# Four half-projections among the modulation rows, and a table of step distances per head pair

**Profile.** How to read it: one execution, slowest core, us unless ns; L and a number is a source line. 1 busy time by engine, 2 the same in 40 slices (tenths; PEclk the granted TensorE clock), 3 DMA queues, 4 the chain that set the end, 5 groups by cost and what they waited for, 6 DMA issues and landing times.

```text
span 1677.5 us, 25060 instructions
## 1 busy us (share of the span) xinstructions
PE 1561.3 (93%) x9287; PEld 1304.3 (78%) x9287; DVE 1033.3 (62%) x1436; ACT 774.2 (46%) x1044; POOL 231.3 (14%) x236
## 2 busy tenths in 40 slices
PE   4778999898989999999998999999999999999997
PEld 0357888787878888989876788888888888888785
DVE  1245888989796858575565644444444444777553
ACT  5446353434354655556444644444444444343342
POOL 2000232323232333235200000000000000000000
PEclk9899999998999999999999999999999999999999
DMA  9984645555555445554365566666666666888553
GB/s 358 400 307 155 199 132 201 179 185 167 185 191 163 139 152 181 161 192 158 126 204 148 160 191 189 188 188 188 188 195 190 188 188 200 320 310 314 199 187 113
DMA packets 182785, 334.58 MB, mean 199 GB/s; under 512 B 14706, under 2 KB 80354, under 8 KB 181793
## 3 DMA queue, kind: packets, MB, share of 16 engines
q1 hardware_dynamic: 182002, 330.89, 61.1%
q0 software_dynamic: 688, 2.39, 0.5%
HBM read 331.15 MB, written 2.10 MB: 199 GB/s over the span
## 4 chain that ended last, share of the span: by engine, by line
PE 74%; DVE 12%; DMA 6%; issue 4%; ACT 2%; POOL 1%; SPq 0%; DVEq 0%; ACTq 0%; POOLq 0%
PE PS L1739 61%; DMA first<-in_w_mod_dram 5%; DVE cacc L1597 3%; DVE w_lo L1315 3%; PE PS L1949 2%; DVE sil L1425 2%; PE PS L2042 2%; PE PS L1997 1%; PE PS L1745 1%; PE PS L1939 1%; PE PS L1897 1%; PE PS L1832 1%; PE PS L1962 1%; DVE gh L1483 1%; DMA raw<-in_w_in_dram 1%
## 5 line engine op out<-in xcount | busy, mean ns | idle before, releaser
L886 ACT ACTIVATE w_hi<-raw 128x1024 fp32r<-128x1024 f32 x426 | 447.3, 1056 | 527.5 <-PE PS L1739 445.6
L1282 DVE TENSOR_TENSOR w_lo<-raw,w_hi 128x1024 fp32r<-128x1024 f32 x264 | 323.0, 1225 | 324.4 <-ACT w_hi L886 324.3
L1739 PE MATMUL PS<-w_hi,h_hi 128*128 128x512 f32 x704 | 275.5, 391 | 1.2 <-DVE h_lo L1337 1.2
L1739 PE MATMUL PS<-w_hi,h_lo 128*128 128x512 f32 x704 | 274.8, 390 | 0.0
L1739 PE MATMUL PS<-w_lo,h_hi 128*128 128x512 f32 x704 | 274.5, 390 | 0.0
L1315 DVE TENSOR_TENSOR w_lo<-raw,w_hi 128x1024 fp32r<-128x1024 f32 x162 | 201.3, 1251 | 73.7 <-ACT w_hi L886 73.5
L1739 PE MATMUL PS<-h_hi,w_hi 128*128 128x256 f32 (+1 forms) x784 | 239.0, 305 | 1.8 <-DVE ub L1577 1.8
L1739 PE MATMUL PS<-h_lo,w_hi 128*128 128x256 f32 (+1 forms) x784 | 222.4, 284 | 0.0
L1739 PE MATMUL PS<-h_hi,w_lo 128*128 128x256 f32 (+1 forms) x784 | 222.4, 284 | 0.0
L1739 PEld LDWEIGHTS PS<-h_hi,w_hi 128*128 128x128 f32 (+1 forms) x784 | 149.9, 191 | 36.4 <-issue 29.6
L1739 PEld LDWEIGHTS PS<-w_hi,h_hi 128*128 128x128 f32 x704 | 132.6, 188 | 28.7 <-DVE h_lo L1337 1.4
(11 more groups left out here) (318 smaller groups left out, 2384.0 us busy)
## 6 DMA issues: line engine op xcount, KB each, us to landing
raw<-in_w_in_dram SPq DMA_DIRECT2D x128, 512.0 KB, 3.9
raw<-in_w_mod_dram SPq DMA_DIRECT2D x96, 512.0 KB, 5.0
raw<-in_w_gate_dram SPq DMA_DIRECT2D x88, 512.0 KB, 3.7
raw<-in_w_up_dram SPq DMA_DIRECT2D x88, 512.0 KB, 3.7
raw<-in_w_down_dram SPq DMA_DIRECT2D x88, 512.0 KB, 4.2
first<-in_w_mod_dram SPq DMA_DIRECT2D x64, 512.0 KB, 9.3
raw<-in_w_out_dram SPq DMA_DIRECT2D x32, 512.0 KB, 4.2
gin<-in_w_mod_dram SPq DMA_DIRECT2D x32, 512.0 KB, 5.7
```

Source lines behind the costliest of these rows:

```text
L886: act.activation(out_ap, in_ap, ACT.Copy).then_inc(S[kind], 1)
L1282: dve.tensor_tensor(w_lo[:, slot, :], raw[:, (R0 + n) % RING, :], w_hi[:, slot, :].bitcast(F32), ALU.subtract).then_inc(S["lo"], 1)
L1739: ins = pe.matmul(out_ap, a[i], b[j], start=start and n == 0, stop=stop and n == 2, skip_group_check=grouped)
```

**Timings so far.**

- time, three executions: 1685.98, 1679.52, 1678.64 us (median 1679.52)
- the profiled execution: 1679.17 us, span 1677.5 us
- granted TensorE clock, mean: 0.980
- busy: PE, PEld, DVE, ACT, POOL: 93%, 78%, 62%, 46%, 14%
- HBM over the span: 199 GB/s, 331.15 MB read
- chain that ended last: PE 74%, DVE 12%, DMA 6%, issue 4%, ACT 2%, POOL 1%

**Reference program.**

```python
mod = (jax.nn.silu(c) @ w_mod[i] + b_mod[i])[:, None, :]
mod_c = jax.nn.silu(c_ctx) @ w_mod[i] + b_mod[i]
sh1, sc1, g1, sh2, sc2, g2 = jnp.split(mod, 6, axis=-1)
h = modulate(rms_norm(x, mix_norm_pre[i]), sh1, sc1)
hc = modulate(rms_norm(ctx, mix_norm_pre[i]), sh1c, sc1c)
p = h @ w_in[i]
pc = hc @ (w_in[i][:, :STATE_END] if last else w_in[i])
qc, kc, vc, bc, gc = delta_inputs(pc, ...)      # conv of 5, silu, l2 norms, beta, g
o_c, s_ctx = bidir_gated_delta(qc, kc, vc, bc, gc, zero_state)
o_lat, _ = bidir_gated_delta(q, k, v, bl, gl, s_ctx)
mix = jnp.concatenate([
    delta_output(o_lat, p[..., STATE_END:Z_END], delta_out_norm[i]),
    conformer_branch(p[..., Z_END:], conf_dw[i], conf_ln_w[i], conf_ln_b[i], rows)], axis=-1)
x = x + g1 * rms_norm(mix @ w_out[i], mix_norm_post[i])
hf = modulate(rms_norm(x, ffn_norm_pre[i]), sh2, sc2)
x = x + g2 * rms_norm(swiglu(hf, w_gate[i], w_up[i], w_down[i]), ffn_norm_post[i])
```

**Change tried.** The plan alone changes; no instruction is new in kind. The column unit ("g", LAT, 0) joins the three that are begun on the first half of the features, so eight weight units in place of six lie among the modulation rows, behind rows 19, 20, 22, 23, 25, 26, 28 and 30 in place of 20, 22, ..., 30. Its PSUM bank is 3, so the first gate row waits until its gate values have been read. The gate rows are counted by the units of the column units that are not early. Each entry of AFTER becomes a list with one distance for each of the eight (sequence, head pair); the second state step gets a distance of its own; GAP of the state queue goes from 3 to 4, "gates" from 16 to 19, "rush" (late convolution steps hurried) from 1 to 0. The stream's order stays as it was, now written out.

```diff
...
+MRB = 3
...
-GAP = {"solve": 2, "state": 3, "ready": 2}
-AFTER = {"nr": 4, "nr_last": 5, "nx": 1, "nx_last": 3, "xf": 0, "xf1": 0, "yone": 2, "seed": 0, "z": 4, "xy": 1, "vb": 0, "vn": 6, "st": 5, "o": 4, "on": 6, "oT": 5, "nsq": 0, "kn": 4, "kT": 4, "kk": 0, "kk1": 0, "mneg": 3, "kc": 8, "mhi": 6, "qnsq": 8, "qn": 2, "qT": 4, "qfree": 5, "qk": 2, "qT2": 6, "qk1": 1, "taps": 4, "csilu": 11, "nat": 13, "gates": 16, "conv": 4, "rush": 1}
+GAP = {"solve": 2, "state": 4, "ready": 2}
+AFTER = {"nr": [5, 4, 4, 4, 4, 4, 4, 4], "nr_last": [4, 5, 5, 5, 5, 7, 3, 5], "nx": [3, 0, 1, 1, 2, 2, 2, 2],
+         "nx_last": [5, 4, 6, 8, 5, 3, 5, 5], "xf": [3, 2, 1, 2, 2, 2, 2, 2], "xf1": [0, 0, 2, 1, 0, 0, 0, 0],
+         "yone": [2, 2, 2, 2, 2, 2, 2, 2], "seed": [5, 2, 1, 1, 2, 2, 2, 2], "z": [4, 4, 4, 4, 4, 4, 4, 4],
+         "xy": [2, 0, 1, 1, 1, 2, 1, 1], "vb": [0, 0, 1, 0, 0, 0, 0, 0], "vn": [3, 4, 3, 4, 5, 5, 5, 4],
+         "st": [5, 5, 5, 5, 5, 5, 5, 5], "o": [4, 4, 4, 4, 5, 4, 4, 4], "on": [7, 7, 7, 7, 8, 7, 7, 7],
+         "oT": [4, 4, 4, 4, 5, 4, 4, 4], "nsq": [0, 1, 1, 1, 1, 1, 1, 1], "kn": [4, 4, 4, 4, 4, 4, 4, 4],
+         "kT": [4, 4, 4, 4, 4, 4, 4, 4], "kk": [0, 0, 0, 0, 0, 0, 0, 0], "kk1": [2, 2, 2, 2, 2, 2, 1, 2],
+         "mneg": [1, 1, 1, 1, 0, 4, 1, 1], "kc": [9, 8, 8, 8, 7, 8, 8, 8], "mhi": [4, 4, 4, 4, 2, 2, 4, 4],
+         "qnsq": [10, 8, 8, 8, 8, 8, 7, 8], "qn": [0, 0, 0, 0, 1, 0, 0, 0], "qT": [6, 4, 5, 4, 4, 4, 4, 4],
+         "qfree": [2, 4, 4, 4, 3, 4, 4, 4], "qk": [3, 2, 2, 2, 2, 0, 2, 2], "qT2": [6, 6, 4, 6, 5, 6, 6, 6],
+         "qk1": [0, 0, 0, 0, 1, 1, 1, 1], "taps": [4, 4, 4, 4, 4, 4, 4, 4], "csilu": [12, 10, 10, 10, 12, 9, 10, 12],
+         "nat": [15, 13, 10, 13, 13, 13, 13, 13], "gates": 19, "conv": 4, "rush": 0, "vb1": [1, 1, 1, 1, 0, 0, 0, 0]}
...
 def solved(m):
...
-    ch.append(([("seed", (s, p)), ("xadd", (s, p, 0)), ("mk", (s, p, 1))], [(AFTER["seed"], ("yone", (s, p)))]))
+    ch.append(([("seed", (s, p)), ("xadd", (s, p, 0)), ("mk", (s, p, 1))], [(AFTER["seed"][m], ("yone", (s, p)))]))
...
 def state_steps(m):
...
-            [] if first else [("ks", (s, p, i)), ("r", (s, p, i))]), [] if i else [(AFTER["vb"], ("xf", (s, p, 1)))]))
+            [] if first else [("ks", (s, p, i)), ("r", (s, p, i))]), [(AFTER["vb1"][m], ("st", (s, p, 0)))] if i else [(AFTER["vb"][m], ("xf", (s, p, 1)))]))
...
-EARLY = [("k", CTX, 0), ("v", CTX, 0), ("a", LAT, 0)]
+EARLY = [("k", CTX, 0), ("v", CTX, 0), ("a", LAT, 0), ("g", LAT, 0)]
...
-        if n >= NMOD // 2 + 4 and n % 2 == 0 and early:
+        if n in (19, 20, 22, 23, 25, 26, 28, 30) and early:
             cu, g = early.pop(0)
             unit(("win", cu, g), QS, beside)
...
-    total = 4 * (len(STREAM) - 1) - 2 * len(EARLY)
+    total = 4 * (len(STREAM) - 1 - len(EARLY))
...
         for g in range(2 if cu in EARLY else 0, 4):
             unit(("win", cu, g), QS, beside)
-            done += 1
+            done += cu not in EARLY
             gates(MR * KT * done // total - (MR * KT - len(mr)))
...
                 elif kind == "mrm":
                     grp, j = key
                     if j == 0:
-                        need(pe, *(("mrc", grp - 1) if grp else ("zero",)))
+                        for r in [("mrc", (grp - 1,))] if grp else first_read(EARLY[MRB]):
+                            need(pe, r[0], *r[1])
```

More of the change, by code:

```diff
@@ L70 @@
 GATE_STEPS = ["bac", "baT", "bsig", "ny", "nex", "nln", "gg", "pref", "eall", "nbe"]
-STREAM = [cu for n in range(NP) for cu in (("k", CTX, n), ("v", CTX, n), ("a", LAT, n), ("g", LAT, n))] + [
-    cu for n in range(NP) for cu in ([("k", LAT, n), ("v", LAT, n), ("q", LAT, n)] + ([("z", LAT, n - 1)] if n else []))] + [
-    ("z", LAT, NP - 1)]
+STREAM = [("k", CTX, 0), ("v", CTX, 0), ("a", LAT, 0), ("g", LAT, 0), ("k", CTX, 1), ("v", CTX, 1), ("a", LAT, 1), ("g", LAT, 1), ("k", CTX, 2), ("v", CTX, 2), ("a", LAT, 2), ("g", LAT, 2), ("k", CTX, 3), ("v", CTX, 3), ("a", LAT, 3), ("g", LAT, 3), ("k", LAT, 0), ("v", LAT, 0), ("q", LAT, 0), ("k", LAT, 1), ("v", LAT, 1), ("q", LAT, 1), ("z", LAT, 0), ("k", LAT, 2), ("v", LAT, 2), ("q", LAT, 2), ("z", LAT, 1), ("k", LAT, 3), ("v", LAT, 3), ("q", LAT, 3), ("z", LAT, 2), ("z", LAT, 3)]
 CUS = STREAM
@@ L82 @@
 QS = 4
-GAP = {"solve": 2, "state": 3, "ready": 2}
-AFTER = {"nr": 4, "nr_last": 5, "nx": 1, "nx_last": 3, "xf": 0, "xf1": 0, "yone": 2, "seed": 0, "z": 4, "xy": 1, "vb": 0, "vn": 6, "st": 5, "o": 4, "on": 6, "oT": 5, "nsq": 0, "kn": 4, "kT": 4, "kk": 0, "kk1": 0, "mneg": 3, "kc": 8, "mhi": 6, "qnsq": 8, "qn": 2, "qT": 4, "qfree": 5, "qk": 2, "qT2": 6, "qk1": 1, "taps": 4, "csilu": 11, "nat": 13, "gates": 16, "conv": 4, "rush": 1}
+GAP = {"solve": 2, "state": 4, "ready": 2}
+AFTER = {"nr": [5, 4, 4, 4, 4, 4, 4, 4], "nr_last": [4, 5, 5, 5, 5, 7, 3, 5], "nx": [3, 0, 1, 1, 2, 2, 2, 2],
+         "nx_last": [5, 4, 6, 8, 5, 3, 5, 5], "xf": [3, 2, 1, 2, 2, 2, 2, 2], "xf1": [0, 0, 2, 1, 0, 0, 0, 0],
+         "yone": [2, 2, 2, 2, 2, 2, 2, 2], "seed": [5, 2, 1, 1, 2, 2, 2, 2], "z": [4, 4, 4, 4, 4, 4, 4, 4],
[4 rows of a table added]
+         "mneg": [1, 1, 1, 1, 0, 4, 1, 1], "kc": [9, 8, 8, 8, 7, 8, 8, 8], "mhi": [4, 4, 4, 4, 2, 2, 4, 4],
[3 more added lines that the diff above has]
+         "nat": [15, 13, 10, 13, 13, 13, 13, 13], "gates": 19, "conv": 4, "rush": 0, "vb1": [1, 1, 1, 1, 0, 0, 0, 0]}
+MIX = {"ba0": 1, "ba1": 5}
 def solved(m):
@@ L92, in solved @@
     if m:
-        ch = [([("nr", o) for o in old] + [("nrr", o) for o in old], [(AFTER["nr"], ("xadd", (*PAIRS[m - 1], LEVELS - 1)))]), ([("nx", old[0])], [(AFTER["nx"], ("nr", old[1]))]),
-              ([("xf", old[0]), ("nx", old[1])], [(AFTER["xf"], ("nx", old[0]))]), ([("xf", old[1])], [(AFTER["xf1"], ("nx", old[1]))])]
-    ch.append(([("yone", (s, p))], [(AFTER["yone"], ("mk", (s, p, 0)))]))
-    ch.append(([("seed", (s, p)), ("xadd", (s, p, 0)), ("mk", (s, p, 1))], [(AFTER["seed"], ("yone", (s, p)))]))
+        ch = [([("nr", o) for o in old] + [("nrr", o) for o in old], [(AFTER["nr"][m - 1], ("xadd", (*PAIRS[m - 1], LEVELS - 1)))]), ([("nx", old[0])], [(AFTER["nx"][m - 1], ("nr", old[1]))]),
+              ([("xf", old[0]), ("nx", old[1])], [(AFTER["xf"][m - 1], ("nx", old[0]))]), ([("xf", old[1])], [(AFTER["xf1"][m - 1], ("nx", old[1]))])]
+    ch.append(([("yone", (s, p))], [(AFTER["yone"][m], ("mk", (s, p, 0)))]))
+    ch.append(([("seed", (s, p)), ("xadd", (s, p, 0)), ("mk", (s, p, 1))], [(AFTER["seed"][m], ("yone", (s, p)))]))
     for l in range(1, LEVELS):
-        ch.append(([("z", (s, p, l))], [(AFTER["z"], ("xadd", (s, p, l - 1)))]))
+        ch.append(([("z", (s, p, l))], [(AFTER["z"][m], ("xadd", (s, p, l - 1)))]))
         ch.append(([("zc", (s, p, l)), ("xy", (s, p, l)), ("xadd", (s, p, l))] + (
-            [("mk", (s, p, l + 1))] if l + 1 < LEVELS else [("mlo", (s, p, t)) for t in range(NT)]), [(AFTER["xy"], ("z", (s, p, l)))]))
+            [("mk", (s, p, l + 1))] if l + 1 < LEVELS else [("mlo", (s, p, t)) for t in range(NT)]), [(AFTER["xy"][m], ("z", (s, p, l)))]))
     return ch
@@ L106, in last_solved @@
     both = [(*PAIRS[-1], t) for t in range(NT)]
-    return [([("nr", k) for k in both] + [("nrr", k) for k in both], [(AFTER["nr_last"], ("xadd", (*PAIRS[-1], LEVELS - 1)))]), ([("nx", k) for k in both], [(AFTER["nx_last"], ("nr", both[1]))]),
+    return [([("nr", k) for k in both] + [("nrr", k) for k in both], [(AFTER["nr_last"][len(PAIRS) - 1], ("xadd", (*PAIRS[-1], LEVELS - 1)))]), ([("nx", k) for k in both], [(AFTER["nx_last"][len(PAIRS) - 1], ("nr", both[1]))]),
             ([("xf", k) for k in both], [])]
@@ L115, in keys_ready @@
     old = (*PAIRS[m - 1], 1) if m else None
[L116 to L123, removed]
+    return [([("nsq", (s, "k", p)), ("nrt", (s, "k", p)), ("gm", (*t0, 0))], [(AFTER["nsq"][m], ("natc", ("k", s, p)))]),
+            ([("nrc", (s, "k", p)), ("kn", (s, "k", p))], [(AFTER["kn"][m], ("nsq", (s, "k", p)))]),
+            ([("kT", (s, p)), ("kTc", (s, p)), ("dec", (*t0, 0)), ("edec", (*t0, 0)), ("gm", (*t1, 0))], [(AFTER["kT"][m], ("kn", (s, "k", p)))]),
+            ([("kk", t0), ("gk", t0), ("dec", (*t1, 0)), ("edec", (*t1, 0))], [(AFTER["kk"][m], ("kT", (s, p)))]),
+            ([("kk", t1), ("gk", t1)], [(AFTER["kk1"][m], ("dec", (*t1, 0)))]),
+            ([("mneg", k) for k in both], [(AFTER["mneg"][m], ("mlo", old))] if m else []),
+            ([("kc", (s, p)), ("mk", (s, p, 0))], [(AFTER["kc"][m], ("nr", old))] if m else []),
+            ([("mhi", k) for k in both], [(AFTER["mhi"][m], ("nx", old))] if m else [])]
@@ L126, in queries_ready @@
 def queries_ready(p):
     t0, t1 = (LAT, p, 0), (LAT, p, 1)
[L129 to L135, removed]
+    return [([("nsq", (LAT, "q", p)), ("nrt", (LAT, "q", p)), ("gm", (*t0, 1))], [(AFTER["qnsq"][NP + p], ("natc", ("q", LAT, p)))]),
+            ([("nrc", (LAT, "q", p)), ("kn", (LAT, "q", p)), ("qdec", (p, 1))], [(AFTER["qn"][NP + p], ("nsq", (LAT, "q", p)))]),
```

(25 more changed lines are left out.)

**After the run.** Change in run time: -0.23%.

The changed kernel takes 1675.68 us (median of 22 runs) against 1680.31 us for the kernel before (median of 22); the ratio is 0.9977 with a 95% interval of 0.9968 to 0.9985, which is about 4 us less (2.5 to 5.4). The profiled execution took 1678.24 us, with a span of 1676.5 us at a mean granted clock of 0.981.

What follows compares the result with a forecast made beforehand. The prediction took DMA to bound the modulation rows' second half and TensorE, with VectorE close behind, the mixer. Early projection -4 us and distances -7 us summed to -11 us: 1668 us, range 1656 to 1679.

Steps and rivals of the forecast that it cites:

- Step 1: Fourth early projection moves two 512 KB weight units from mixer to modulation rows: 6.7 us off, 2.7 us added, net about -4 us.
- Step 2: Mixer: new distances give back about 10 us of TensorE's waits, less 3 us for new waits: net -7 us.
- the three waits: TensorE's waits in the mixer: 8.0 us for pi, 6.1 for the silu, 6.1 for ScalarE's copy of pi; about 10 us back.
- The wait for the gate rows' loads: Gate rows' loads start some units later, into a DMA that has room; counted as nothing.
- The silu and turn distances: Five pairs of eight get three or four slots between silu and turn, not two; a third of 6.1 us back.
- Step 3: Sum of early projection and distances over the kernel: -4 - 7 = -11 us, 1668 us.
- The other side that was named: Longer distances stretch eight pairs' serial solve, TensorE stands 20 us at the mixer's end: 1689 us; slower had chance 0.08.

**Why the prediction was wrong in size.**

The prediction said 1668 us, made of 4 us from the early projection and 7 us from the distances. The kernel became faster, as forecast, but by 4 us. That the sign came out right is partly luck: each of the two parts, put in alone, makes the kernel slower.

**The main cause.** The change first makes a loss of its own and then takes it back. The early projection puts the first context pair's steps eight slots later against the units behind it (a slot is a quarter of a weight unit, the step by which the plan counts), and that order of steps costs 16 to 18 us: with the fourth early projection alone the kernel took 1698.8 us (ratio 1.0107, 1.0093 to 1.0122), and with the eight slots of delay alone, without any early projection more, 1697.0 us (1.0096, 1.0072 to 1.0121). The new distances of the context pairs take this back: with these old and all else changed the kernel took 1699.0 us (1.0110, 1.0085 to 1.0135). And they take back no more: with the latent pairs' distances old and all else changed the time was that of the kernel before (1.0002, 0.9988 to 1.0017). With the latent pairs' distances in as well, the 4 us are left (0.9977). In the traces these take away a 2.4 us wait for pi (an operand of the seed, the solve's first product) and a stretch of lower clock at the last pair's seed, after which the changed kernel stands 4.0 us ahead of the one with the latent distances old. The kernel before has no such wait there, and by the end of the traces 1.5 of the 4.0 us are left, so where the 4 us against the kernel before lie is not shown. Put in another order the parts have other sizes: the distances alone, on the old order, cost 13 us (1.0075). They are no saving of their own but fitted to the order that the early projection makes.

**Step 1, the early projection's 4 us, is not to be seen.** The forecast took two weight units of 3.3 us off a stage bound by TensorE and added 2.7 us to a stage bound by DMA. The second term was near: the modulation rows end 3.4 us later. The first, 6.7 us in all, was priced by the wrong stage. The units came off the stretch right behind the modulation rows, where TensorE waits for others: of TensorE's waits between 110 and 150 us, the one for the silu's input from VectorE is, with the fourth early projection and with the eight slots alone,

```profile
PE PS L1740 <- DVE sil L1426: 4.7, 1, 4.7
```

```profile
PE PS L1740 <- DVE sil L1426: 2.5, 1, 2.5
```

so 2.2 us of what was taken off came back as a longer wait. At the end of the first g unit, the last one ahead of the stretch that both do alike, the kernel with the early projection stands 0.5 us ahead of the other in the traces (167.4 and 167.9 us), where 4 had been forecast. These two kernels have the same order of steps from the second k unit on; their ratios differ by 0.0011, about 2 us in disfavour of the early projection, with an interval of roughly 3 us less to 7 us more (the two half widths in quadrature). No saving is shown, though one of 2 to 3 us is not ruled out.

**Step 2, the waits that longer distances give back, failed at its reading of the lists.** The forecast counted on longer seed distances for most of 8 us. The solve queue's own spacing of two slots already holds those of seven pairs of the eight; only the first pair's 5 changes the plan. For that pair the forecast's mechanism is seen: with the first pair's four solve distances old TensorE waits 3.2 us for pi at its seed, in the changed kernel it does not wait. With the seed list alone beside the early projection the kernel took 1695.2 us, about 3 us less than without it (1.0091 against 1.0107, within the interval). Its traced execution took 1689.2 us, with a wait for pi of 9.6 us between 150 and 720 us in place of 17.1; the other three took 1695.0 to 1696.4, and what became of the wait there is not shown. In the traces of the whole change the three waits of which the forecast wanted 10 us back went from 20.2 to 17.9 us: the wait for pi fell from 8.0 to 2.9 us and that for the silu from 6.1 to 3.0, while the one for ScalarE's copy of pi, of which a third was to come back, rose from 6.1 to 12.0. The wait for the gate rows' loads, which the forecast counted as nothing, went from 2.2 to 4.1 us. Between 300 and 500 us the changed kernel's TensorE is busy 90 to 93% and its VectorE 92 to 96%, each in its own order; that a wait which leaves one place has little room to vanish is argued from this, not shown. The silu and turn distances, from which the forecast took 2 us, show no worth for the context pairs: with these old the changed kernel took 1677.8 us (0.9978, 0.9966 to 0.9991).

**Step 3, adding the two parts, was the largest miss.** It took the distances and the early projection for two terms of a sum, -7 and -4 us. Alone they measured +13 and +18 us, and together -4. One slot number shows what they do together: where the plan puts the second context pair's seed (seed opens a pair's solve; nr, nx and xf are its closing steps, which stand ahead of the next pair's seed), counted in slots from the first early unit. From the fourth context pair on, the seeds stand on the same slots in all these kernels.

| kernel | slot | against the kernel before |
|---|---|---|
| before | 118 | 0 |
| distances alone | 124 | +13 us |
| early projection alone | 126 | +18 us |
| eight slots of delay alone | 126 | +16 us |
| changed, context distances old | 126 | +18 us |
| changed, one distance for all pairs | 126 | +8 us |
| changed, first pair's nr, nx, xf, seed old | 128 | +11 us |
| early projection and seed list | 129 | +15 us |
| changed, context silu and turn old | 130 | -4 us |
| changed, latent distances old | 132 | 0 us |
| changed | 132 | -4 us |

All kernels at 124 to 129 lose, those at 118 and at 130 to 132 do not. The slot marks the order; that it sets the loss is not shown. At the same 126 the loss is 8 us or 16 to 18, and the kernels at 129 and 130, one slot and 19 us apart, differ in many other distances. The first pair's longer nr, nx, xf and seed move the second and third pair's solve four slots further, and without these four the changed kernel took 1692.9 us (1.0067). In the stretch where the context pairs are solved it needed 285.7 us against 271.1 for the same 1956 matmuls: TensorE was idle 28.8 us against 23.0, and busy 256.9 against 248.1 at a mean clock of 0.93 against 0.97. What the order costs without any new distance is seen in the same stretch: 281.9 us with the eight slots alone against 263.3 before, through TensorE's idle time (32.3 against 19.5 us) and a lower mean granted clock (0.95 against 0.97). Why these orders are bad is shown for a part of one wait only: at the first seed, on VectorE, mn (from which pi is made) and pi stand behind convolution steps, which make about 2.6 of 5.1 us, an estimate from the trace. That the same holds for the others is argued, not shown.

**The other side that was named,** solves that finish late and a TensorE that stands at the mixer's end, did not come in any run: behind the mixer TensorE's longest wait is 5.6 us in every one of these kernels, as before. In the plan each later pair starts from its own k projection, so the lag of the first three pairs is gone by the fourth. The loss that did come lies in the middle, and it is hidden in the change's sum. An early projection with the old order of steps was not tried; its silu would have to stand eight slots nearer to its projection. Nor were the state queue's wider gap (3 to 4) and the gates' longer distance (16 to 19) put back alone.

**What to carry to other kernels.**

In a plan of in-order queues where two engines are both near 90% busy, moving a unit moves all that is counted from it: price the new order of steps, not only the unit's own time, and do not add a new set of distances as a second saving when it was fitted to that order. Before counting on a longer distance, see whether another spacing already holds it, and try each half of such a change alone; here both lost 13 to 18 us and the whole won 4. See too where a traced execution stands among the others of its kernel, before a wait in it is taken for the kernel's. And work taken from a stretch is worth its time only if the engine that did it was the bound in just that stretch.

**What was not expected of the hardware.**

A short wait can go with a loss longer than itself: a wait of 2.4 us for pi at the last seed, in the kernel with the latent pairs' distances old, went with a mean clock of 0.93 in 26 us where the changed kernel had 1.00, and the unit ended 4.0 us later. The same in the large: the changed kernel without the first pair's four distances had a mean clock of 0.93 in the context stretch, and TensorE was busy 256.9 us there, against 248.1 us at 0.97 for the same 1956 matmuls. These 8.8 us are more than the 5.8 us by which its idle time grew. Whether the waits brought the clock down was not tested. The clock also differs where the listed waits hardly do: between 888 and 950 us it was 0.94 with the latent distances old and 0.89 in the changed kernel, and TensorE's longest waits there (5.6, 1.4 and 1.2 us) are the same in both.
